# Modulation blocks of a two-layer diffusion backbone: row-group sums and turns by a product with ones, through HBM

**Profile.** How to read it: one execution, slowest core, us unless ns; L and a number is a source line. 1 busy time by engine, 2 the same in 40 slices (tenths; PEclk the granted TensorE clock), 3 DMA queues, 4 the chain that set the end, 5 groups by cost and what they waited for, 6 DMA issues and landing times.

```text
span 1486.4 us, 23015 instructions
## 1 busy us (share of the span) xinstructions
PE 1422.9 (96%) x8916; PEld 1260.0 (85%) x8916; DVE 1053.4 (71%) x1699; ACT 546.5 (37%) x981; POOL 75.5 (5%) x140
## 2 busy tenths in 40 slices
PE   4999999899899999999999999989999999999996
PEld 3899998666688998998999879868899899889985
DVE  3694566677667976776776796756797677677678
ACT  3333352266426422332332244443642233223322
POOL 1300000010200000000000010001000000000001
PEclk8999999999999999999999999999999999999998
DMA  9701233586722412312221522551231231222151
GB/s 315 221 29 58 86 119 123 164 274 210 269 86 71 143 58 86 114 59 84 85 85 58 212 76 66 180 198 58 71 142 59 84 114 63 79 85 88 58 180 71
DMA packets 131084, 173.80 MB, mean 117 GB/s; under 512 B 3682, under 2 KB 103386, under 8 KB 130994
## 3 DMA queue, kind: packets, MB, share of 16 engines
q1 hardware_dynamic: 123250, 146.57, 30.5%
q0 software_dynamic: 6928, 23.34, 4.7%
q10 hardware_dynamic: 816, 2.65, 0.5%
HBM read 163.63 MB, written 8.91 MB: 116 GB/s over the span
## 4 chain that ended last, share of the span: by engine, by line
PE 82%; DVE 8%; ACT 5%; issue 2%; DMA 2%; POOL 0%; SPq 0%; DVEq 0%; ACTq 0%
PE ps L728 39%; PE ps L1233 20%; PE ps L710 7%; PE ps L719 4%; PE ps L763 3%; DVE convT L1892 2%; PE ps L1072 1%; PE ps L1095 1%; ACT h_full L1603 1%; DVE wlo L1806 1%; ACT whi L1345 1%; ACT tmp L1603 1%; PE ps L1083 1%; DMA vec_rows<-in_b_mod_l 1%; DMA raw<-in_w_mod_l 1%
## 5 line engine op out<-in xcount | busy, mean ns | idle before, releaser
L1345 ACT ACTIVATE whi<-raw 128x512 fp32r<-128x512 f32 (+2 forms) x186 | 175.4, 953 | 370.6 <-PE ps L728 308.6
L728 PE MATMUL ps<-whi,hid_hi 128*128 128x512 f32 x640 | 249.6, 390 | 0.0
L728 PE MATMUL ps<-wlo,hid_hi 128*128 128x512 f32 x640 | 249.2, 389 | 0.0
L728 PE MATMUL ps<-whi,hid_lo 128*128 128x512 f32 x640 | 249.0, 389 | 0.0
L1806 DVE TENSOR_TENSOR wlo<-raw,whi 128x512 fp32r<-128x512 f32 (+2 forms) x186 | 201.7, 1093 | 25.4 <-ACT whi L1345 21.9
L2246 DVE TENSOR_TENSOR acc<-acc,ps 128x512 f32<-128x512 f32 x120 | 80.2, 683 | 121.8 <-PE ps L728 121.8
L728 PE MATMUL ps<-whi,h_hi 128*128 128x256 f32 (+1 forms) x480 | 157.5, 328 | 4.6 <-DVE h_lo L2608 2.6
L728 PE MATMUL ps<-wlo,h_hi 128*128 128x256 f32 (+1 forms) x480 | 153.5, 320 | 0.0
L728 PE MATMUL ps<-whi,h_lo 128*128 128x256 f32 (+1 forms) x480 | 153.4, 320 | 0.0
L728 PEld LDWEIGHTS ps<-whi,hid_lo 128*128 128x128 f32 x640 | 120.2, 188 | 25.1
L728 PEld LDWEIGHTS ps<-whi,hid_hi 128*128 128x128 f32 x640 | 120.1, 188 | 25.0 <-DVE wlo L1806 0.8
(11 more groups left out here) (337 smaller groups left out, 2736.0 us busy)
## 6 DMA issues: line engine op xcount, KB each, us to landing
raw<-in_w_mod_l SPq DMA_DIRECT2D x39, 1024.0 KB, 5.3
raw<-in_w_up_l SPq DMA_DIRECT2D x32, 1024.0 KB, 5.5
raw<-in_w_down_l SPq DMA_DIRECT2D x32, 1024.0 KB, 4.9
raw<-in_w_in_l SPq DMA_DIRECT2D x12, 1024.0 KB, 5.2
raw_att<-in_w_mod_l SPq DMA_DIRECT2D x5, 1024.0 KB, 7.6
raw<-in_w_out_l SPq DMA_DIRECT2D x5, 1024.0 KB, 5.0
x_spill<-x_tok POOLq DMA_DIRECT2D x10, 512.0 KB, 2.9
x_tok<-x_spill POOLq DMA_DIRECT2D x10, 512.0 KB, 6.0
```

The source lines that it names most:

```text
L728: mm = pe.matmul(out, a_of(still, k), w_of(part, k), start=(first and k == 0 and part == 0 and still == 0), stop=(last and k == nk - 1 and ...
L1345: act.activation(ring_piece(whi, w, g), piece(w, g), ACT.Copy).then_inc(hi_done, 1)
```

**Old kernel.**

- median of 3 runs: 1488.91 us (1488.26 to 1489.28)
- span of the profiled execution: 1486.4 us
- time of the runs outside the span, by the median: 2.5 us
- PE busy: 1422.9 us (96%)
- DVE busy: 1053.4 us (71%)
- ACT busy: 546.5 us (37%)
- POOL busy: 75.5 us (5%)
- DMA moved: 173.80 MB, mean 117 GB/s

**Task.**

```python
def modulation(cond, w_mod, b_mod):
    m = jax.nn.silu(cond) @ w_mod + b_mod
    return jnp.split(m[..., None, :], N_MOD, axis=-1)

def modulate(x, shift, scale):
    return x * (1 + scale) + shift
```

**Modification.** The stream's order of the modulation blocks changes: the mixer gate of layer 0 comes first, then the vector blocks, and the MLP gate of layer 0 last, among blocks 8 to 39 as before. The eight gate blocks of layer 1 stay where they were. From block 8 on:

- PE's `mod_product` waits for the copy of the block before, and no longer for its finish; the per-block turns, the bias product of layer 1's gates and DVE's and ACT's per-block finishes go.
- After the copy ACT stores each condition's four rows to HBM by two DMAs of 4 KB in all (`store_rows`, L1394: `gate_parts`, `vec_parts`), and the copy of a block waits until the stores of the block two before have landed (`row_st`).
- When a vector or gate is complete, POOL loads its rows again (`load_gate_rows`, L634, 32 KB; the vectors by three DMAs of 64 KB), with (group, condition, eighth of the row) on the partitions. One product with a table of ones sums the four groups and turns the rows: `sum16` for a gate (L812), `sum32` for two vectors (L1205).
- DVE adds the bias: `vec_bias` (L1894, six small operations) and `gate_bias` (L1902). A gate is then turned back by a transpose to 16 rows of 128 (`gate_turn`, L817), ACT copies and stores it (`copy_gate`, L1401, `store_gate`, L1406), and POOL's `spread_gate` (L640) brings it as 128 equal rows of 8 KB into `gate` by one DMA of 1 MB. The gate's readers wait for that DMA (`gate_in`).
- `fold_norms` moves from attention to `project_out(0)`; the bias rows, the selector tables and their loads go; semaphores that were one per layer become one for both.

The core of the diff:

```diff
@@ -90,8 +88,8 @@
...
-    mods = [(0, b) for b in range(12, 20)] + [(1, b) for b in list(range(0, 8)) + list(range(12, 20))]
-    mods += [(0, b) for b in list(range(8, 12)) + list(range(20, 24))]
+    mods = [(0, b) for b in list(range(8, 12)) + list(range(12, 20))]
+    mods += [(1, b) for b in list(range(0, 8)) + list(range(12, 20))] + [(0, b) for b in range(20, 24)]
...
@@ -480,9 +479,25 @@
...
+        GATE_SUM, GATE_TURN = (9, 14, 16, 18), (10, 15, 17, 19)
+        AFTER_SUM, AFTER_TURN = M_MIX + 10 + 12, M_MIX + 10 + 14
+        ROWS_OF_GATE = (M_MIX + 4, M_TAIL, M_TAIL + 4, M_TAIL + 8)
+        ROWS_OF_VECS = M_TAIL - 4
...
@@ -618,19 +628,39 @@
...
+            def load_gate_rows(n, slot):
+
+                rows_stored(pool, ROWS_OF_GATE[n])
+                pool.dma_start(sum_rows[slot][0:64], A["gate_parts"][n].rearrange("g c (f p) -> (g c f) p", p=P)) \
+                    .then_inc(gate_rows_ld, 16)
+
+            def spread_gate(n):
+
+                pool.wait_ge(gate_out, 16 * (n + 1))
+                pool.dma_start(gate[:, 1 - n % 2], A["gate_sums"][n:n + 1].rearrange("a r p -> (a r p)")
+                               .rearrange("(c n) -> c n", c=2).partition_broadcast(P)).then_inc(gate_in[1 - n % 2], 16)
+
             for t in range(NT):
                 if t == LAT:
                     pool.wait_ge(pt_tr, NA)
                     for tt in range(LAT):
                         fetch_x(tt)
                 pool.wait_ge(o_sq, NH_A * (t + 1))
-                if t < 2:
-                    pool.wait_ge(ib_ev, 6 * NT)
-                    pool.dma_start(gbias[:, t, :], A["b_mod_l0"][(2 + 3 * t) * D:(3 + 3 * t) * D].partition_broadcast(P)) \
-                        .then_inc(ld_gb, 16)
                 if t >= 2:
                     pool.wait_ge(o_ok, t - 1)
                 rsqrt(rr[:, t % 2, :], ss[:, t % 2, :], 4, 1.0 / 128, o_rs)
+                if t == 0:
+                    pool.wait_ge(ib_ev, 6 * NT)
+                    load_gate_rows(0, 0)
+                if t == 2:
+                    spread_gate(0)
+                if t == 3:
+                    pool.wait_ge(mod_tr, GATE_SUM[0])
+                    rows_stored(pool, ROWS_OF_VECS)
+                    for n in range(3):
+                        pool.dma_start(sum_rows[n][:], A["vec_parts"][n].rearrange("g j c (f p) -> (g j c f) p", p=P)) \
+                            .then_inc(vec_rows_ld, 16)
+            load_gate_rows(1, 3)
...
@@ -691,8 +722,14 @@
...
+            pool.wait_ge(mod_tr, GATE_SUM[1])
+            load_gate_rows(2, 0)
+            pool.wait_ge(mod_tr, GATE_SUM[2])
+            load_gate_rows(3, 1)
+            spread_gate(2)
             load_gb(2)
             norm_share(2)
+            spread_gate(3)
...
@@ -742,52 +779,42 @@
...
             def mod_product(m):
 
-                b = 6 if m < M_MIX else 7
-                _, layer, blk = S[mod_k[m]]
                 raw_ready(pe, mod_k[m])
-                if m < M_MIX and m >= 1:
+                if m < M_MIX:
+                    lo = 6 * 512
+                    if m >= 1:
+                        pe.wait_ge(mod_row, m)
+                else:
+                    lo = 7 * 512
                     pe.wait_ge(mod_row, m)
-                if m - 1 in first_gates and TURN_BANK[m - 1] != 7 and m < M_TAIL:
-                    pe.wait_ge(row_lo, m - first_gates[0])
-                elif M_MIX <= m <= M_TAIL:
-                    pe.wait_ge(mod_out, m)
-                if m > M_TAIL:
-                    pe.wait_ge(mod_row, m)
-                gates = m in gate_blocks and layer == 1
-                if gates:
-                    pe.matmul(ps[0:32, b * 512:b * 512 + BW],
-                              ident[:, 24 * layer + blk:24 * layer + blk + 1].to_broadcast([P, 32]), bmod[:],
-                              start=True, stop=False)
+                    if m == AFTER_SUM:
+                        pe.wait_ge(mod_out, M_MIX + 1)
+                    if m == AFTER_TURN:
+                        pe.wait_ge(gate_cp, 1)
                 for k in range(KT):
                     g = k % 4
-                    mm = pe.matmul(ps[32 * g:32 * g + 32, b * 512:b * 512 + BW], cpad[:, k, :],
-                                   raw_block(mod_k[m])[:, k * BW:(k + 1) * BW], start=(k < 4 and (k > 0 or not gates)), stop=(k >= 4))
+                    mm = pe.matmul(ps[32 * g:32 * g + 32, lo:lo + BW], cpad[:, k, :],
+                                   raw_block(mod_k[m])[:, k * BW:(k + 1) * BW], start=(k < 4), stop=(k >= 4))
                 mm.then_inc(mod_main, 1)
 
             def mod_turn(m):
 
-                b = TURN_BANK[m]
                 pe.wait_ge(mod_row, m + 1)
-                if m in first_gates:
-                    pe.wait_ge(row_lo, m - first_gates[0] + 1)
+                if m >= 1:
                     pe.wait_ge(mod_out, m)
-                    for c in range(2):
-                        for part, rows in enumerate((modrow_r[:, m % 2, :], rowlo[:])):
-                            mm = pe.matmul(bank(b, c * BW, (c + 1) * BW), selr[:, c, :], rows, start=(part == 0), stop=(part == 1))
-                    mm.then_inc(mod_tr, 1)
-                    return
-                if m < M_MIX and m >= 1:
-                    pe.wait_ge(mod_out, m)
-                if m >= M_TAIL:
-                    pe.wait_ge(mod_out, m)
-                if m in gate_blocks:
-                    for c in range(2):
-                        mm = pe.matmul(bank(b, c * BW, (c + 1) * BW), selr[:, c, :].bitcast(F32),
-                                       modrow[:, m % 2, :], start=True, stop=True)
-                else:
-                    for n in range(2):
-                        mm = pe.transpose(bank(b, n * P, (n + 1) * P), modrow[:, m % 2, n * P:(n + 1) * P], ident)
+                for n in range(2):
+                    mm = pe.transpose(bank(7, n * P, (n + 1) * P), modrow[:, m % 2, n * P:(n + 1) * P], ident)
                 mm.then_inc(mod_tr, 1)
+
+            def gate_sum(n, slot, b, lo):
+
+                pe.wait_ge(gate_rows_ld, 16 * (n + 1))
+                pe.matmul(bank(b, lo, lo + 16), sum_rows[slot][0:64], sum16[0:64], start=True, stop=True).then_inc(mod_tr, 1)
+
+            def gate_turn(n, b, lo):
+
+                pe.wait_ge(mod_out, M_MIX + n + 1)
+                pe.transpose(ps[0:16, b * 512 + lo:b * 512 + lo + P], gateT[:], ident).then_inc(mod_tr, 1)
...
@@ -1133,8 +1150,12 @@
...
-                if a != SKIP:
-                    site_turn()
+                if a == 11:
+                    pe.wait_ge(mod_row, AFTER_SUM)
+                    gate_sum(0, 0, 7, 0)
+                if a == 13:
+                    pe.wait_ge(mod_row, AFTER_TURN)
+                    gate_turn(0, 7, 0)
...
@@ -1172,17 +1196,25 @@
...
+                if layer == 0:
+                    pe.wait_ge(vec_rows_ld, 16 * 3)
+                    for n in range(3):
+                        pe.matmul(bank(2, 32 * n, 32 * n + 32), sum_rows[n][:], sum32, start=True, stop=True) \
+                            .then_inc(mod_tr, 1)
+                gate_sum(2 * layer + 1, (3, 1)[layer], 2, 96)
                 for n, (j, t) in enumerate(LAST):
+                    if n == 2:
+                        gate_turn(2 * layer + 1, 2, 128)
...
@@ -1297,10 +1329,12 @@
...
                 m = M_TAIL + n - 6
-                if M_TAIL < m <= 48:
-                    mod_turn(m - 1)
                 if M_TAIL <= m <= 47:
                     mod_product(m)
+                if n == 12:
+                    gate_sum(2, 0, 6, 0)
+                if n == 14:
+                    gate_turn(2, 6, 128)
...
@@ -1345,12 +1379,31 @@
...
             def mod_rows(m):
-                b = 6 if m < M_MIX else 7
+                lo = (6 if m < M_MIX else 7) * 512
                 act.wait_ge(mod_main, m + 1)
-                if m >= 2:
+                if m >= M_MIX + 2:
+                    act.wait_ge(row_st[m % 2], 32 * ((m - M_MIX) // 2))
+                elif m >= 2:
                     act.wait_ge(mod_tr, m - 1)
-                act.activation((modrow_r if m in first_gates else modrow)[:, m % 2, :], bank(b, 0, BW), ACT.Copy) \
-                    .then_inc(mod_row, 1)
+                act.activation(modrow[:, m % 2, :], ps[:, lo:lo + BW], ACT.Copy).then_inc(mod_row, 1)
+
+            def store_rows(m):
+
+                act.wait_ge(mod_row, m + 1)
+                for c in range(2):
+                    act.dma_start(stored_at(m)[:, c], modrow[c:128:32, m % 2, :]).then_inc(row_st[m % 2], 16)
+
+            def copy_gate(n, b, lo):
+
+                act.wait_ge(mod_tr, GATE_TURN[n])
+                if n >= 1:
+                    act.wait_ge(gate_out, 16 * n)
+                act.activation(gate_row[0:16], ps[0:16, b * 512 + lo:b * 512 + lo + P], ACT.Copy).then_inc(gate_cp, 1)
+
+            def store_gate(n):
+
+                act.wait_ge(gate_cp, n + 1)
```

(74 more changed lines are left out.)

214 lines of the change are left out of this document (99 added, 115 removed).

**Effect.** Faster: a run takes 0.5% less time than it did.

The changed kernel takes 1480.84 us in the median of five runs (1479.79 to 1485.11), the kernel before 1488.62 (1487.84 to 1489.28): ratio 0.995, 95% interval 0.9936 to 0.9963. It is faster by 7.8 us, or 0.5%; 13.5 were forecast. The profiled execution of the change ran 1482.81 with a span of 1481.0, so 1.8 us lie outside, not the 2.5 that I got by mixing a span and a median of different runs. Between the two profiled executions the gain is 5.4.

A forecast was written before the change was run, and what follows sets the result against it. PE, busy 1422.9 of 1486.4 us, was taken as the bound. Terms 2.0 + 0.7 + 1.9 + 4.2 − 1.1 + 6.0 − 0.25 = 13.45 gave span 1473.0, time 1475.4; 8-in-10 range 1468 to 1483.

The forecast's parts named there:

- L: Layer 1's tail: time from issue to landing of a 4 KB store, taken as 3.0 us, bounds 2.0 and 9.0.
- SSD stage: Blocks 8 to 17: PE's turns and the last turn's finish on DVE go; gain 2.0 us, bounds 1.5 and 2.5.
- Vector blocks in attention: Attention up to a = 13: the 0.22 turn goes from ten periods, 0.07 gained per iteration; 0.7 us (0 to 2.2).
- First gate blocks: Attention, a = 14 and 15: without selector products and the wait for their copies, period 5.74 becomes 4.8; gain 1.9 us.
- End of attention: From scores of a = 16 to layer 0's project_out: gate turns, additions and fold_norms go; gain 4.2 us, bounds 3.3 and 6.2.
- four blocks need 11.0: End of attention: the four last 1 MB blocks stream at 380 GB/s in 11.0 us, plus 2.0 till landing.
- the spread eats the attention's end: Rival, end of attention: gate 0's spread takes the stream; that term is 0 to 1, time 1479.4; chance 0.18.
- project_out of layer 0: New PE products, and DVE's additions and fold_norms ahead of its last split, make PE late; loss 1.1 us (0.6 to 1.7).
- Tail: Layer 1's pooling tail: turn and bias product go, period 3.45; gain 5.5 us, plus 0.5 for block 40's bias product.
- the rival of the stores: Rival, layer 1's tail: ACT's row copy waits for store landings; at L = 5 the tail loses 4.5; chance 0.14.
- The formula, L + 0.45: Layer 1's tail: with two modrow slots, a block's period is at least L + 0.45; 3.45 us at L = 3.0.
- I count it hidden: Layer 1's tail, n = 12: PE's wait for gate 2's rows, some 5 us, issued about 4 us before, costs nothing.
- project_out of layer 1: Layer 1's project_out gets two small products on PE; loss 0.25 us.

The follow-up runs named there:

- later spread: The changed kernel with gate 0's 1 MB spread issued behind the loads of the vectors' rows on POOL: 1481.92 us, ratio 0.995 against the kernel before.
- three slots: The changed kernel with three slots instead of two for the copied rows in modrow: 1485.32 us, ratio 0.9972 against the kernel before.

**Why the prediction was right, and where its terms failed.**

The sign was right, and the time lies in the range for 8 in 10 (1468 to 1483), though outside the forecast's own range of 1472 to 1478. The sum was 5.7 too large by the medians, 8.0 by the traced spans. That it still held has luck in it. The two largest terms that failed were 9.7 of the 13.45 and came to −0.1. Two rivals, each priced alone, came true together, and for both together there was no price: with the forecast's own formula at L = 5, and 0.7 for the end of attention, it is 13.45 less 3.5 (from 4.2 to 0.7) less 10.0 (from 5.5 to −4.5), nothing. The gain that is left comes from the small terms, 1.65 better than forecast, and from a tail that lost 0.8 and not 4.5. Point by point:

- **SSD stage** (2.0): 2.5, the upper bound: about the size of all ten turns and the finish of the last (2.2 and 0.4).
- **Vector blocks in attention** (0.7): 0.9. The step held: the period fell from 4.86 to 4.80, and the loop through ACT took over. What the forecast did not see is which instruction of ACT was worth moving: the row copy.
- **First gate blocks** (1.9): 1.9.
- **End of attention** (4.2): 0.7. The term was mis-sized twice. The spread's price was right, 2.8 worked out and 3.0 measured, but the 4.2 charged only part of it; in full it was 3.3. And the base was not right: without the spread I gave 16.5 from the request of the last blocks to project_out, and it is 19.35. The step that failed is "four blocks need 11.0", as if all four could be asked for together. With the later spread SP's requests are spread over 10.17 us: the last is issued at 377.6, when the product of a block before it has ended (376.50 to 377.61), and its load alone stands with 5.28 on the chain. The trace of before had shown it. I read the first request and not the row behind it, of the other three:

```profile
372.24 10.96 SPq L520 DMA_DIRECT2D raw<-in_w_mod_l  x3
```

  The rival "the spread eats the attention's end" is what happened, with 0 to 1 left of the term.
- **project_out of layer 0** (−1.1): −1.3, but by another engine. DVE's late split was to hold PE. The chain shows no wait: the split ran from 420.45 for 2.29, and PE's own new products are most of the price.

```profile
416.81 0.59 PE ps L1205 x6
417.40 0.32 PE ps L812 x2
...
423.39 0.11 PE ps L817
```

  These are 1.0 together; three products with `sum32` take 0.59, about 0.2 each, and the six bias additions on DVE together 0.57, half of what I gave them.
- **Tail** (5.5): −0.8. Two steps failed. L was taken as 3.0 "because the bytes are few"; it is 4.6 to 5.2 on the chain, and the rival of the stores, worked out for L = 5 with a loss of 4.5, was nearer. The formula, L + 0.45, held where it applied: the row copies of blocks 42 to 47 start at 952.44, 954.41, 959.44, 965.29, 970.91 and 976.07, so four of the five periods are 5.0 to 5.9. Three of these end with a wait for a store and the last with PE's wait for gate 2's rows; only the first, 2.0, waited for neither. That is why 0.8 was lost and not 4.5. And PE's wait for gate 2's rows, "I count it hidden", stood on the chain with a load of 4.87. Taking that wait away alone gave 4.75; taking the loop away alone gave 0.8, since the other wait stood beside it; taking both away put the stream of blocks on the chain.
- **project_out of layer 1** (−0.25): 0.9. The two products cost 0.43 by their times in layer 0, but the stretch at half clock that the kernel before had from 989 to 993 is not there in this execution; it had one earlier, inside the tail. That is no gain of the change: six of the twelve traces have it in project_out again.

L goes with the stream. In the tail 4 KB (4.56, 5.23) and 8 KB (5.0) landed alike. The same store of 8 KB (`gate_sums`) by the same engine, first in the tail, then in project_out of layer 1 (KB each, us to landing):

```profile
gate_sums<-gate_row ACTq DMA_DIRECT2D x1, 8.0 KB, 5.0
```

```profile
gate_sums<-gate_row ACTq DMA_DIRECT2D x1, 8.0 KB, 1.3
```

The Trainium skill, DMA: Bandwidth & Descriptors, section "Latency and other measured facts", has the fixed cost shrink with a lighter load on HBM; the trace agrees, with 5.0 in a stretch of some 250 GB/s and 1.3 where nothing else moved (0.01 MB in 1008 to 1030). The other two stores of this kind, at 353.57 and 423.83, each beside a load of 1 MB, took 3.2 and 4.8. The Trainium skill, DMA: Bandwidth & Descriptors, section "Anatomy of one DMA", gives a fixed cost of about 2.0 us for GpSimd's path; these stores of ACT lie on both sides of it. No run changed the stream alone, so the cause is read from four landings and not shown by an experiment.

What stays open: how much of the scatter between runs of one kernel comes from which stretch. The runs of a kernel follow their mean granted clock (three slots: 1479.81 at 0.988, 1489.02 at 0.982), but a trace is there of one run of each kernel only.

**What to carry to other kernels.**

When work leaves a busy engine, ask for each stretch what stands next behind it, and price a wait that is "hidden" by naming the instruction that ends later; here three limits stood within 5 us of each other (the tail took 45.5 with all of them, 40.7 without the first, 41.6 to 42.1 without the first two), and removing one of two parallel waits showed 0.8 where 3 had been expected. A small transfer's landing is to be taken from a stretch with the same stream, not from the row nearest in bytes: 1.3 and 5.0 us for the same store. A large transfer that is needed only later is to be issued behind the loads that the engine waits for: it was worth about 3 us in its place here, though the runs of that edit alone do not show it. And a row of a view is to be read with the rows behind it: the request that mattered was the last of four.

**What was unexpected of the hardware.**

TensorE's granted clock, 1.00 around them, stood at 0.50 (the level of 1.2 GHz) in four stretches of the changed kernel: 367 to 370, 377 to 380, 954 to 957 and 967 to 974. Ahead of each, or in it, PE had waited 2.2 to 3.9 us. Not every such wait was followed by a fall: PE waited 3.4 us ahead of project_out of layer 1 (to 982.78), and the clock stayed at 1.00 through 996. A pool product took 3.27 at half clock instead of 1.97. Executions of one kernel differed by up to 11 us, and by their mean clock of 0.981 to 0.989. An issue of a store took ACT 0.48 to 0.49, not SP's 0.37; in the attention loop it ran beside its activation and delayed nothing.
